# RG-LRU block: another order of VectorE's work per head, another filling of the last two heads

**Profile.** How to read it: one execution, slowest core, us unless ns; L and a number is a source line. 1 busy time by engine, 2 the same in 40 slices (tenths; PEclk the granted TensorE clock), 3 DMA queues, 4 the chain that set the end, 5 groups by cost and what they waited for, 6 DMA issues and landing times.

```text
span 1124.6 us, 14215 instructions; the slowest of 8 cores (1122.9 to 1124.6 us)
## 1 busy us (share of the span) xinstructions
PE 996.1 (89%) x4880; PEld 449.7 (40%) x4880; DVE 546.2 (49%) x669; ACT 482.7 (43%) x687; POOL 201.7 (18%) x154
## 2 busy tenths in 40 slices
PE   1377899989998987699898999999999999999995
PEld 0132434444444443244343444444444444444442
DVE  4656534677976886535574764122412241224123
ACT  3457255568677877821514345211320132023201
POOL 2000012156346424613334001000000000000000
PEclk9997989999999998999999999999999999999998
DMA  9953301443444221494315977960120012001201
GB/s 218 237 112 125 59 5 16 69 64 59 67 67 71 52 47 19 64 178 148 129 74 127 197 137 144 180 140 0 76 76 1 1 75 76 1 1 75 76 1 75
DMA packets 20918, 93.80 MB, mean 83 GB/s; under 512 B 2417, under 2 KB 5105, under 8 KB 13810
## 3 DMA queue, kind: packets, MB, share of 16 engines
q0 software_dynamic: 12960, 45.09, 24.7%
q1 hardware_dynamic: 7890, 47.81, 12.0%
HBM read 121.20 MB, written 16.78 MB: 123 GB/s over the span
## 4 chain that ended last, share of the span: by engine, by line
PE 82%; DMA 5%; DVE 5%; issue 4%; ACT 3%; POOL 1%; DVEq 0%; SPq 0%; ACTq 0%; POOLq 0%
PE bank L567 20%; PE bank L552 20%; PE bank L374 6%; PE bank L472 5%; PE bank L456 5%; PE bank L498 5%; PE bank L527 5%; PE bank L514 4%; DMA wf<-win 4%; PE bank L441 3%; PE bank L359 3%; PE bank L386 2%; PE bank L423 1%; PE bank L464 1%; PE bank L416 1%
## 5 line engine op out<-in xcount | busy, mean ns | idle before, releaser
L552 PE MATMUL bank<-hT,w_s 128*128 128x512 bf16 x1024 | 222.3, 379 | 0.0
L567 PE MATMUL bank<-hid,w_s 128*128 128x512 bf16 x1024 | 221.7, 379 | 0.0
L552 PEld LDWEIGHTS bank<-hT,w_s 128*128 128x128 bf16 x1024 | 100.2, 98 | 122.2 <-issue 2.3
L567 PEld LDWEIGHTS bank<-hid,w_s 128*128 128x128 bf16 x1024 | 100.2, 98 | 120.8
L835 ACT ACTIVATE hid<-bank 128x512 bf16<-128x512 f32 x128 | 76.3, 596 | 133.3 <-PE bank L552 133.2
L1141 DVE TENSOR_TENSOR hid<-hid 128x512 bf16<-128x512 bf16 x128 | 53.6, 425 | 141.4 <-ACT hid L835 141.3
L1327 POOL TENSOR_TENSOR thr<-aa 128x2304 f32<-128x2304 f32 x16 | 66.7, 4170 | 54.7 <-ACT aa L763 54.7
L472 PE MATMUL bank<-hT,wy 128*128 128x512 bf16 x256 | 63.0, 392 | 9.1 <-ACT yt L786 8.8
L374 PE MATMUL bank<-hT,wx 128*128 128x512 bf16 x256 | 59.7, 387 | 7.5 <-DVE uxp L1018 7.5
L498 PE MATMUL bank<-hT,wg_s 128*128 128x512 bf16 x256 | 59.8, 395 | 6.3 <-ACT g L801 6.3
L456 PE MATMUL bank<-hT,wg_s 128*128 128x512 bf16 x256 | 59.8, 379 | 4.1 <-ACT g2b L781 2.7
(11 more groups left out here) (143 smaller groups left out, 1283.9 us busy)
## 6 DMA issues: line engine op xcount, KB each, us to landing
w_s<-w POOLq DMA_DIRECT2D x16, 1024.0 KB, 21.3
xb<-x SPq DMA_DIRECT2D x4, 2048.0 KB, 16.1
wmb_s<-wmb POOLq DMA_DIRECT2D x16, 512.0 KB, 6.4
xp<-x SPq DMA_DIRECT2D x8, 1024.0 KB, 8.7
x_scr<-xp SPq DMA_DIRECT2D x8, 1024.0 KB, 7.9
wma<-wma POOLq DMA_DIRECT2D x4, 1024.0 KB, 20.3
x2a<-x_scr SPq DMA_DIRECT2D x4, 1024.0 KB, 6.5
x2b<-x_scr SPq DMA_DIRECT2D x4, 1024.0 KB, 9.1
```

The lines of the kernel that those rows point to most:

```text
L552: ins = e.matmul(banks[W1B[i % 4]][:], lhsT=w1[:, ff, k, :], rhs=hT[:, b, k, :], start=k == 0, stop=k == 7)
L567: ins = e.matmul(banks[W2B[i % 3]][:], lhsT=w2[:, j, f, :], rhs=hid[:, f, :], start=f == 0, stop=f == 31)
```

**Timings so far.**

| | us |
|---|---|
| median of three runs (lowest to highest) | 1126.39 (1125.58 to 1127.09) |
| the profiled execution's own time | 1126.24 |
| its span on the slowest core | 1124.6 |
| TensorE matmul busy | 996.1 (89%) |
| VectorE busy | 546.2 (49%) |
| ScalarE busy | 482.7 (43%) |
| GpSimd busy | 201.7 (18%) |
| TensorE busy in 350 to 390 us (a middle head) | 36.34 of 40 |
| TensorE busy in 430 to 470 us (heads 6 and 7) | 28.73 of 40 |

**Reference program.**

```python
h_lat = modulate(rms_norm(x, g_mix[i]), sh1, sc1)
ux_l, uy_l, uf_l, ug_l = split_in_cols(h_lat @ w_in[i])
xc_l = depthwise_conv(ux_l, conv_w[i], conv_b[i])
# per direction and head, in rglru_coeffs:
r = sigmoid(xh @ w_a + b_a)
gate = sigmoid(xh @ w_x + b_x)
log_a = -LRU_C * r * softplus(-lam)
a = exp(log_a)
bterm = sqrt(-expm1(2.0 * log_a)) * (gate * xc)
# linear_scan: h[t] = a[t] * h[t-1] + bterm[t], one forward, one reversed; y_lru = h_f + h_b
y_a = (y_lru * gelu(uy)) @ w_lru_out
y_b = fourier_mix(uf) @ w_f_out
merged = sigmoid(ug[..., :D_MODEL]) * y_a + sigmoid(ug[..., D_MODEL:]) * y_b
x = x + gt1 * (merged @ w_out)
# then a modulated squared-ReLU MLP with gated residual, and a last rms_norm
```

**Modification.** In heads 1 to 5 VectorE evicts the convolution between the two scans, evicts the first x-projection block ahead of the second gated input, and does both scale_x after the four Fourier products. In head 6 the convolution of head 7 moves on TensorE from ahead of the second direction's gates to behind them, and two of the four Fourier gate products move ahead of them. In head 7 the last gelu projection moves from the end of the head to the middle, its weights come into the x projection's buffer, and the Fourier output moves to the end. The merge gate's and the LRU output's weights are split in halves at other addresses, and the merge gate's first half is loaded at the start of head 7. The lookups of these halves in gate1 and lru_out and the order of the PSUM bank list follow suit and are left out below.

```diff
--- before.py
+++ after.py
...
@@ -162,8 +162,8 @@
     umid = at("umid", [128, 4], BF16, o + 2112)


-    wg1 = at("wg1_s", [128, 8, 8, 128], BF16, R2)
-    wlru = at("wlru_s", [128, 8, 8, 128], BF16, R2 + 16 * KB)
+    wg1 = [at("wg1_s%d" % i, [128, 4, 8, 128], BF16, R2 + (16 - 8 * i) * KB) for i in range(2)]
+    wlru = [at("wlru_s%d" % i, [128, 4, 8, 128], BF16, R2 + (24 - 24 * i) * KB) for i in range(2)]
     g1 = [at("g1%d" % i, [128, 8, 512], BF16, R2 + (32 + 8 * i) * KB) for i in range(2)]
     wout = at("wout_s", [128, 8, 8, 128], BF16, R2 + 48 * KB)
     xp0 = at("xp0", [128, 8, 512], F32, R2 + 64 * KB)
...
@@ -465,11 +463,14 @@
             ins.then_inc(pe_fo, 1)

         def in_y(h, b):
-            if b == 0:
+            if b == 0 and h < 7:
                 e.wait_ge(d_wy, 16 * (h + 1))
+            if b == 0 and h == 7:
+                e.wait_ge(d_wx, 16 * 9)
+            w = wx if h == 7 else wy
             bank = bank_for("uy", 4 * h + b)
             for k in range(8):
-                ins = e.matmul(bank[:], lhsT=wy[:, k, :], rhs=hT[:, b, k, :], start=k == 0, stop=k == 7)
+                ins = e.matmul(bank[:], lhsT=w[:, k, :], rhs=hT[:, b, k, :], start=k == 0, stop=k == 7)
             ins.then_inc(pe_uy, 1)

         def mod_rest(h, j):
...
@@ -623,29 +624,35 @@
                     conv(1, b)
                 elif b < 4:
                     in_y(h - 1, b)
+            if h == 7:
+                for b in range(4):
+                    in_y(7, b)
             mod_rest(h, 0)
             if h == 0:
                 seq_dft(0)
                 seq_dft(1)
-            elif h < 7:
+            elif h < 6:
                 for b in range(5):
                     conv(h + 1, b)
             else:
-                for b in range(4):
-                    gate2(7, b)
+                gate2(h, 0)
+                gate2(h, 1)
             for b in range(5):
                 gates(h, 1, b)
                 if b < 4:
                     if h == 0:
                         seq_dft(2 + b)
-                    elif h < 7:
+                    elif h < 6:
                         gate2(h, b)
-                    else:
-                        four_out(7, b)
+                    elif b % 2 == 0:
+                        gate2(h, 2 + b // 2)
             mod_rest(h, 1)
             if h < 6:
                 for b in range(5):
                     in_x(h + 2, b)
+            if h == 6:
+                for b in range(5):
+                    conv(7, b)
             if h == 0:
                 seq_dft(6)
                 seq_dft(7)
@@ -654,10 +661,7 @@
                 for b in range(4):
                     gate2(0, b)
             for b in range(4):
-                if h < 7:
-                    four_out(h, b)
-                else:
-                    in_y(7, b)
+                four_out(h, b)
             mod_rest(h, 2)
         gate1(0)
         gate1(1)
@@ -903,19 +907,24 @@
                 gates(h, 0, b)
                 if h > 0 and b < 4:
                     gelu(h - 1, b)
+            if h == 7:
+                for b in range(4):
+                    gelu(7, b)
             decay(h, 0)
             if h == 0:
                 p_out(0)
                 p_out(1)
-            if h == 7:
-                for b in range(4):
-                    gate2(7, b)
+            if h >= 6:
+                gate2(h, 0)
+                gate2(h, 1)
             for b in range(5):
                 gates(h, 1, b)
                 if b < 4 and h == 0:
                     p_out(2 + b)
-                elif b < 4 and h < 7:
+                elif b < 4 and h < 6:
                     gate2(h, b)
+                elif b < 4 and b % 2 == 0:
+                    gate2(h, 2 + b // 2)
             decay(h, 1)
             root_gate(h, 0)
             if h + 2 < 8:
@@ -927,8 +936,6 @@
                 e.wait_ge(v_yf, 16)
                 for b in range(4):
                     gate2(0, b)
-        for b in range(4):
-            gelu(7, b)
         gate1(0)
         gate1(1)
         squares2(0)
@@ -1218,37 +1225,41 @@
         for h in range(8):
             if h > 1:
                 scan(h - 1, 0)
-            if h > 0:
-                scan(h - 1, 1)
-                mod_rest(h, 0)
-            if h < 7:
+            mod_rest(h, 0)
+            if h < 6:
                 for b in range(5):
                     conv_out(h + 1, b)
             if h > 0:
+                scan(h - 1, 1)
                 both(h - 1)
             gate_x(h, 0)
             if h == 0:
                 for n in range(6):
                     y_four(n)
-            if h == 7:
-                for b in range(4):
-                    four_out(7, b)
             mod_rest(h, 1)
+            if h < 6:
+                x_out(h + 2, 0)
+            if h == 6:
+                conv_out(7, 0)
+                conv_out(7, 1)
             gate_x(h, 1)
             if h < 6:
-                for b in range(5):
+                for b in range(1, 5):
                     x_out(h + 2, b)
-            scale_x(h, 0)
+            if h == 6:
+                for b in range(2, 5):
+                    conv_out(7, b)
             if h == 0:
+                scale_x(0, 0)
                 y_four(6)
                 y_four(7)
                 scale_x(0, 1)
                 scan(0, 0)
-            if h < 7:
-                for b in range(4):
-                    four_out(h, b)
-                mod_rest(h, 2)
+            for b in range(4):
+                four_out(h, b)
+            mod_rest(h, 2)
             if h > 0:
+                scale_x(h, 0)
                 scale_x(h, 1)
         scan(7, 0)
         scan(7, 1)
@@ -1350,7 +1361,12 @@
         e.wait_ge(pe_sum, 10)
         load_mod(0)
         for h in range(8):
-            if h > 0:
+            if h == 7:
+                e.wait_ge(pe_f, 80)
+                e.dma_start(out=wg1[0][:, 0:2, :, :], in_=wg1_d[0]).then_inc(d_wg1[0], 16)
+                e.wait_ge(v_t1, 14)
+                e.dma_start(out=wg1[0][:, 2:4, :, :], in_=wg1_d[1]).then_inc(d_wg1[1], 16)
+            elif h > 0:
                 load_y(h)
                 if MODS[h][0]:
                     load_mod(mods_before(h, 1))
@@ -1365,11 +1381,14 @@
                 load_mod(mods_before(h, 2))
             if h == 7:
                 e.wait_ge(pe_fo, 32)
-                for i in range(4):
-                    e.dma_start(out=wg1[:, 2 * i:2 * i + 2, :, :], in_=wg1_d[i]).then_inc(d_wg1[i], 16)
+                for i in range(2):
+                    e.dma_start(out=wg1[1][:, 2 * i:2 * i + 2, :, :], in_=wg1_d[2 + i]).then_inc(d_wg1[2 + i], 16)
             square(h, 1)
             if h < 5:
                 load_x(h + 3)
+            if h == 5:
+                e.wait_ge(pe_f, 75)
+                e.dma_start(out=wx[:], in_=win_d[15]).then_inc(d_wx, 16)
             if h == 0:
                 e.wait_ge(pe_ny, 4)
                 load_y(0)
@@ -1379,9 +1398,9 @@
             if MODS[h][2] and mods_before(h + 1, 0) < 16:
                 load_mod(mods_before(h + 1, 0))
         e.wait_ge(v_t2, 32)
-        e.wait_ge(v_t1, 14)
+        e.wait_ge(pe_uy, 32)
         for i in range(4):
-            e.dma_start(out=wlru[:, 2 * i:2 * i + 2, :, :], in_=wlru_d[i]).then_inc(d_wlru[i], 16)
+            e.dma_start(out=wlru[i // 2][:, 2 * (i % 2):2 * (i % 2) + 2, :, :], in_=wlru_d[i]).then_inc(d_wlru[i], 16)
         e.wait_ge(v_h, 15)
         e.wait_ge(a_mult, 16)
         for i in range(2):
```

More of the change, by code:

```diff
@@ L254, in build_program @@
     piece_mod(0, 2)
-    for h in range(1, 7):
+    for h in range(1, 8):
         piece4("uy", h - 1)
+        if h == 7:
+            piece4("uy", 7)
         piece_mod(h, 0)
@@ L261, in build_program @@
         piece_mod(h, 2)
[L262 to L265, removed]
     assert mods_before(7, 2) == 16
@@ L497, in gate1 @@
                 for k in range(8):
-                    ins = e.matmul(banks[4 + i % 2][:], lhsT=wg1[:, dc, k, :], rhs=hT[:, b, k, :], start=k == 0, stop=k == 7)
+                    ins = e.matmul(banks[4 + i % 2][:], lhsT=wg1[dc // 4][:, dc % 4, k, :], rhs=hT[:, b, k, :], start=k == 0, stop=k == 7)
                 ins.then_inc(pe_g1, 1)
@@ L513, in lru_out @@
                 for k in range(8):
-                    ins = e.matmul(banks[i % 2][:], lhsT=wlru[:, dc, k, :], rhs=yt[:, b, k, :], start=k == 0, stop=k == 7)
+                    ins = e.matmul(banks[i % 2][:], lhsT=wlru[dc // 4][:, dc % 4, k, :], rhs=yt[:, b, k, :], start=k == 0, stop=k == 7)
                 ins.then_inc(pe_l, 1)
```

**Outcome.** Run time went up by 2.2%.

The changed kernel takes 1151.72 us (median of four runs, 1149.98 to 1152.60) where the kernel before took 1126.49 in the same comparison; the ratio is estimated at 1.0219, with a 95% interval of 1.0203 to 1.0235. It is slower by 25 us. The profiled execution took 1152.03 us, its span on the slowest core (core 2) 1150.4 us.

What follows compares the result with a forecast made beforehand. TensorE was taken to bound the eight heads, its standstills being waits for evictions. Middle heads giving 12 to 14 us and heads 6 and 7 about 9 to 11 sum to about 22 us: 1104 us, range 1094 to 1115.

Steps and rivals of the forecast that it cites:

- With the convolution's evictions ahead of the second scan they are ready when TensorE gets there, and the Fourier products no longer queue behind scale_x.: Middle heads: moving evictions ahead of one 4.93 us scan removes convolution and Fourier waits, 8.1 and 4.2 us over the stage.
- recurring waits: Middle heads: TensorE's small waits at convolution, x projection and Fourier output, 8.1, 7.5 and 4.2 us, 19.8 us in all.
- 12 to 14 us come back in the middle heads.: Middle heads: 12 to 14 of 19.8 us of small TensorE waits come back, the x projection gaining only partly.
- Heads 6 and 7 give 9 to 11 us.: Heads 6 and 7: about 21 us of long waits and slow matmuls, less some 10 us of new waits.
- The old waits of 8.26 and 8.82 us: Heads 6 and 7: TensorE's long waits, with slow matmuls behind them; with the slow Fourier output about 21 us.
- the new ones foreseen: Heads 6 and 7: Fourier gates queue behind ScalarE's exponential, head 7's Fourier output behind the second gated input; some 10 us.
- The strongest way to the other side: scale_x, now last, holds ScalarE's tanh, 1133 us.: Every head: ScalarE's next tanh is held, TensorE waits; 1 us in seven heads, nothing regained, 1133 us; chance of slower 0.08.

**Why the prediction was wrong.**

The prediction said 22 us faster; the kernel is 25 us slower. The main cause is where the reversed scan now falls. Behind the convolution's evictions it starts just after GpSimd has begun to square the decays, and stands until the square is over: 8.3 us instead of 4.95. The sum, the gelu product and the gated inputs slip with it, and the second gated input then starts under GpSimd's gelu product and takes 5.75 us instead of 2.55. The next evictions of the x projection wait behind it, TensorE stands 4.4 us there in each of heads 1 to 5, its next matmuls run at half the clock, which costs about 2.5 us more, and a head takes 44.1 us instead of 39.15. With that scan alone put back, the kernel took 1127.85 us; with that scan alone moved in the old kernel, 1165.30 us; with the change whole and the two GpSimd products cut to 64 columns, 1111.66 us, where the same cut left the old kernel at 1127.23.

The steps one by one:

- *With the convolution's evictions ahead of the second scan they are ready when TensorE gets there, and the Fourier products no longer queue behind scale_x.* Right: TensorE's recurring waits fell from 8.1 to 1.6 us for the convolution and from 4.2 to 0.5 for the Fourier output.
- *12 to 14 us come back in the middle heads.* This is the step that failed. It took each instruction of VectorE to be as long in its new place as in its old one, and put what GpSimd does meanwhile at nothing. Where GpSimd is out of the way the step nearly holds: with its two products cut short in both kernels a head took 36.53 us against 38.59, which is 10.3 us over five heads (13.1 against the old kernel whole). With them whole, VectorE stands 3.4 and 3.2 us per head, and the five heads lose 24.9. The timeline before did show it: the sum of the two scans took 3.30 us under GpSimd's square and 1.23 us in head 7, where none ran.
- *Heads 6 and 7 give 9 to 11 us.* The old waits of 8.26 and 8.82 us did go, and the new ones foreseen came: the Fourier output of head 7 waits 4.0 us for the second gated input. But one was missed. In the change GpSimd's last square stands in its queue behind weight loads that wait for that Fourier output, ScalarE's last square root waits for it, and the merge gate's tanh stands behind the root: TensorE stood 7.0 us in the merge gate's projection. The stage from head 6 to the LRU's output projection took 107.14 us instead of 107.69. So this term failed too, 0.55 us back instead of 9 to 11. With the square ahead of the loads the kernel took 1143.55 us, 8.2 less than the change, and the stage 99.44 us, 8.25 less than before: but for that place in the queue the term was only a little too large.
- *The strongest way to the other side: scale_x, now last, holds ScalarE's tanh, 1133 us.* Slower came true, but not for this reason: with scale_x still last and only the scan put back the kernel is within 0.2% of the old one.

The Trainium skill has the rule, in "SBUF — State Buffer", section "Who interferes with whom": a VectorE instruction with two inputs in SBUF contends with a GpSimd instruction that reads SBUF, and whichever issues first has the shared port pair for its whole length while the other fully blocks. This case agrees: GpSimd's square ended at 357.96 us, and the scan's end, 362.78 us, is that plus a scan's own 4.95 us to within 0.13 us.

**What to carry to other kernels.**

Before moving a VectorE instruction with two SBUF operands, look at what GpSimd does at the new time, not only at VectorE's own queue. An instruction that is longer in one place than in another of the same trace (here 3.30 against 1.23 us) is the sign of such a neighbour to look for, and since it counts as busy time, a list of waits does not show it. An order that is better on one engine can be worse as a whole because it shifts what overlaps; cutting the suspected neighbour short in both kernels separates the order's own worth (here 10.3 us over five heads) from the overlap. And in GpSimd's queue a weight load that waited 7.64 us for a late product held up the square behind it: compute that others wait for goes ahead of such a load.

**What the runs showed of the hardware.**

- Where a VectorE instruction with two inputs in SBUF and a GpSimd product of two SBUF tensors overlapped, they did not share the time; the later one stood until the earlier was over. The scan of 4.95 us took 8.32 behind the square, the gated input of 2.55 us took 5.75 behind the gelu product. It goes both ways: GpSimd's gelu product, begun 0.29 us after the first gated input, took 6.18 us, where behind head 7 of the kernel before, with VectorE idle, it took 4.06; cut to 64 of 2048 columns but begun in the same place it still took 2.43.
- A VectorE instruction that reads a PSUM bank and writes SBUF was not held: with GpSimd's square of the kernel before running from 379.03 to 383.05 us, the convolution's eviction at 380.17 took 0.75 us as it does elsewhere.
- Behind each wait of 4.4 us TensorE came back slow: five matmuls of 512 columns took 2.34 us, where eight took 1.89, and the granted clock was 0.50 in the 3.6 us behind the wait, where before it had been 1.00. Up to the Fourier output that cost about 2.5 us in each of heads 1 to 5 (5.07 against 2.60 with the scan put back), so of the 7.6 us that the two GpSimd products cost a head about a third is the slower clock and not the wait itself.
